# Attention's causal mask: from a TensorE matmul per block to a VectorE add in PSUM

## The chip, the cores and the metric

The kernel runs on one core of one Trainium2 chip. The metric is the device time of one execution in microseconds (us). A core has TensorE (PE in the rows; its weight loads are PEld), VectorE (DVE), ScalarE (ACT), GpSimd (POOL) and the sync engine (SP), each with a queue of its own that runs in order; they meet only at semaphores. TensorE writes its products into PSUM, eight banks of 128 x 512 float32; VectorE and ScalarE read and write PSUM too.

## The reference, cut to what matters

Two transformer blocks on 512 tokens of width 1024 in float32. The first is an mLSTM with a pooling branch and a feed-forward part; the second has a state-space mixer beside latent attention, and a gated feed-forward part. The change lies in that attention: 16 heads, 96 wide for queries and keys, 64 wide for values, in blocks of 128 queries.

```python
def one_block(i):
    start = i * ATTN_Q_BLOCK                      # 128 queries
    qb = lax.dynamic_slice_in_dim(q, start, ATTN_Q_BLOCK, axis=1)
    s = jnp.einsum('bqhd,bkhd->bhqk', qb, k).astype(jnp.float32) * scale
    qpos = start + jnp.arange(ATTN_Q_BLOCK)
    s = jnp.where(qpos[:, None] >= key_pos[None, :], s, -jnp.inf)
    p = jax.nn.softmax(s, axis=-1).astype(v.dtype)
    return jnp.einsum('bhqk,bkhd->bqhd', p, v)
```

Only the 128 x 128 block on the diagonal is cut by the mask; blocks left of it are whole, and blocks right of it are not computed.

## The kernel before, in words

The program is written by hand: every engine has one function with its instructions in order, and a wait stands ahead of each instruction that needs one. Most of the time is dense products in which a float32 operand is split into a high and a low part (`three`, lines 1384 to 1386). Between the latent projections and the product `mla` stands the attention stage.

A head is four query blocks i = 0 to 3, with 128, 256, 384 and 512 keys. Block i has bank i of PSUM. Each engine walks through the heads:

- TensorE, `scores(hd)`: for each block one matmul of queries by keys (line 1795; the profile shows a float32 matmul as two) and one bf16 matmul of an identity by the mask `causal16`, 0 or -1e30, added to the diagonal 128 columns (line 1796). The second one tells `s3_done`. A block waits for `p3_made` of the head before, since its bank must be free.
- VectorE, `maxima(hd)`: for each block it waits for `s3_done`, takes the row maxima out of PSUM (line 1284) and scales them to a bias (line 1285), which tells `max_made`. The helper `do` makes each instruction wait for the one ahead of it.
- ScalarE: per block the exponential out of PSUM into `p3`, with its row sum (`p3_made`); then, for the head before, three copies of the turned probabilities out of banks 4 to 6 into `pt` (`pt_made`).
- VectorE again: the reciprocals of the row sums, two blocks at a time (line 1295). The second waits for the exponential of block 3. They stand ahead of `maxima` of the next head.
- GpSimd scales `p3` by them (line 1375); TensorE turns the scaled probabilities (`turn_probabilities`, line 1807, ten 128 x 128 transposes a head) one head later, and multiplies them with the values for two heads together (`weighted_values`, line 1820, 16 matmuls a pair) into bank 7.
- In every second head VectorE copies bank 7 out ahead of `maxima` (line 1300) and splits the copy behind it (lines 772 and 773).

TensorE's order in a step is scores of this head, values of an earlier pair (odd steps from 3), turning of the head before. The mask tiles were made early in the program and are in SBUF.

Of the kernel before, what the change touches and what calls it, by code (L numbers as in the profile page):

```python
# [17 lines left out]
P = 128  # L18
# [9 lines left out]
QH, QK, NOPE, ROPE, VD = 16, 96, 64, 32, 64  # L28
# [45 lines left out]
def build(nc, x_d, slabs_d, ada_d, cols_d, gate_w_d, pool_w_d, consts_d, inv_d, rope_d, qkg_d, out_d):  # L74
    f32, f32r, bf16 = mybir.dt.float32, mybir.dt.float32r, mybir.dt.bfloat16
    ALU, ACT, AX = mybir.AluOpType, mybir.ActivationFunctionType, mybir.AxisListType
# [3 lines left out]
    def at(name, shape, dt, offset):  # L80
        return nc.alloc_sbuf_tensor_at(name, [P] + shape, dt, offset=base + offset)
# [16 lines left out]
    ident16, causal16 = mask16[:, 0, :], mask16[:, 1, :]  # L98
# [81 lines left out]
    q2 = at("q2", [QH, S], f32, 64 * K)  # L180
    k2 = at("k2", [QH, S], f32, A)
# [35 lines left out]
    banks = [nc.alloc_psum_tensor(f"bank{n}", [P, S], f32) for n in range(8)]  # L217
    sems = {}

    def sem(name):  # L220
        if name not in sems:
            sems[name] = nc.alloc_semaphore(name)
        return sems[name]
# [20 lines left out]
    def spans(back):  # L244
        out, used = [], 0
        for j in range(TOK):
            lo, hi = (0, P * (j + 1)) if back else (P * j, S)
            out.append((j, lo, hi, used))
            used += hi - lo
        return out  # L250
# [41 lines left out]
    with block:  # L292
# [464 lines left out]
        def _(dve):  # L757
            do = Steps(dve, "dve_step")
# [520 lines left out]
            def maxima(hd):  # L1279

                for i, lo, hi, used in spans(1):
                    dve.wait_ge(sem("s3_done"), TOK * hd + i + 1)
                    top, bias = (mx[:, hd % 2, n, i:i + 1] for n in range(2))
                    do(dve.tensor_reduce(top, banks[i][:, 0:hi], AX.X, ALU.max))
                    do.tell(dve.tensor_scalar(bias, top, q_scale[:, TOK * (hd // HU) + i, hd % HU:hd % HU + 1], -1.0,
                                              ALU.mult, ALU.mult), "max_made", TOK * hd + i + 1)

            maxima(0)
            for step in range(QH + 2):
                if step < QH:  # L1290
                    hd = step
                    for half in range(2):
                        totals = mx[:, hd % 2, 2, 2 * half:2 * half + 2]
                        dve.wait_ge(sem("p3_made"), TOK * hd + 2 * half + 2)
                        do.tell(dve.reciprocal(totals, totals), "totals_inverted", 2 * hd + half + 1)  # L1295
                pair = step // 2 - 1 if step >= 2 and step % 2 else None
                if pair is not None:

                    dve.wait_ge(sem("pv3_done"), pair + 1)
                    do.tell(dve.tensor_copy(ao[:], banks[7][:]), "pair_taken", pair + 1)  # L1300
                if step + 1 < QH:
                    maxima(step + 1)
                if pair is not None:

                    do.tell(split(att[:, 2 * pair, :], att[:, 2 * pair + 1, :], ao[:]), "att_made", pair + 1)
# [73 lines left out]
        def _(pe):  # L1379
# [410 lines left out]
            def scores(hd):  # L1790
                for i, lo, hi, used in spans(1):
                    if hd:

                        pe.wait_ge(sem("p3_made"), TOK * (hd - 1) + i + 1)
                    pe.matmul(banks[i][:, 0:hi], q2[0:QK, hd, P * i:P * i + P], k2[0:QK, hd, 0:hi], start=True, stop=False)
                    pe.matmul(banks[i][:, P * i:hi], ident16, causal16, start=False, stop=True)\
                      .then_inc(sem("s3_done"), 1)

            def turn_probabilities(hd):
# [26 lines left out]
            for step in range(QH + 2):  # L1826
                if step < QH:
                    scores(step)
                if step >= 3 and step % 2:
                    weighted_values((step - 3) // 2)  # L1830
                if 1 <= step <= QH:
                    turn_probabilities(step - 1)
# [108 lines left out]
```

## Time and profile before

| what | before |
|---|---|
| median of three runs | 1797.9 us (1797.38 to 1799.38) |
| the profiled execution's own time | 1797.68 us |
| its span, first to last instruction | 1795.8 us |
| mean granted TensorE clock | 0.973 of full |
| busy: PE / PEld / DVE / ACT / POOL | 94% / 74% / 63% / 38% / 4% |
| chain that ended last: PE / DVE / ACT | 78% / 11% / 6% |
| attention stage, first score matmul to the end of the last values | 1235.6 to 1327.9 us of the span |

The shares are means over stages with different limits, so the attention stage has to be read by itself. TensorE's busy time includes the pipeline's tail of each matmul, whose end is modelled; a PE that is shown busy need not be at its peak. An idle time in brackets is the engine's own just before the instruction, with what ended it.

### The profile page before, as it was taken

The page shows a single profiled execution, that of the slowest core. Times are in us where ns is not written, and L with a number is a line of the kernel's source. Part 1 is how long each engine was busy: PE and PEld are TensorE (multiplying, and loading weights), DVE is VectorE, ACT ScalarE, POOL GpSimd, SP SyncE. Part 2 cuts the span into 40 slices and gives each one's busy share as a digit, 9 for nine tenths or more (in the row PEclk, how much of TensorE's full clock was granted, in tenths as well). Part 3 has the DMA queues.
Part 4 walks back from the last instruction along what each step waited for, and adds up shares of the span by engine and source line. Part 5 has one row for each costly group of instructions (what it writes and reads, how often), then busy time and mean ns, then how long its engine had stood idle before and what let it go on. Part 6 is the DMA issues. An engine that isn't in the chain of part 4 may idle for free.

```text
span 1795.8 us, 19777 instructions
## 1 busy us (share of the span) xinstructions
PE 1685.9 (94%) x7727; PEld 1327.5 (74%) x7727; DVE 1132.7 (63%) x1454; ACT 682.0 (38%) x959; POOL 64.3 (4%) x88
## 2 busy tenths in 40 slices
PE   5999979999999799998999999878999799999998
PEld 2888768888888677876666788765668688888887
DVE  3888866532554558985777834565856777772374
ACT  3433413211231144337776332276841233331231
POOL 0006000000000000000000000001310000000000
PEclk8999989999999999999999999997999899999999
DMA  9444322232222131220211322210002222222222
GB/s 373 170 188 164 141 71 74 103 105 94 94 94 94 70 147 71 94 94 24 71 48 48 141 98 100 94 71 24 1 24 94 71 94 94 94 97 106 103 94 94
DMA packets 25725, 176.26 MB, mean 98 GB/s; under 512 B 2848, under 2 KB 3232, under 8 KB 4896
## 3 DMA queue, kind: packets, MB, share of 16 engines
q1 hardware_dynamic: 21744, 148.62, 23.1%
q10 hardware_dynamic: 3888, 26.38, 3.7%
q8 instruction: 61, 1.00, 0.2%
q14 instruction: 32, 0.26, 0.0%
HBM read 170.53 MB, written 4.46 MB: 97 GB/s over the span
## 4 chain that ended last, share of the span: by engine, by line
PE 78%; DVE 11%; ACT 6%; issue 2%; DMA 2%; ACTq 0%; DVEq 0%
PE bank L1384 24%; PE bank L1386 24%; PE bank L1385 24%; DVE w_lo L767 2%; ACT p L345 2%; DMA ada_chunk<-ada 2%; ACT pt L345 1%; PE bank L1820 1%; DVE p L1152 1%; ACT w_hi L345 1%; PE bank L1704 1%; PE bank L1545 1%; PE bank L1527 1%; PE bank L1679 1%; DVE rs_g L1176 1%
## 5 line engine op out<-in xcount | busy, mean ns | idle before, releaser
L1384 PE MATMUL bank<-h,w_hi 128*128 128x512 f32 x1216 | 485.1, 399 | 37.2 <-DVE h L857 14.8
L1386 PE MATMUL bank<-h,w_lo 128*128 128x512 f32 x1216 | 477.6, 393 | 0.0
L1385 PE MATMUL bank<-h,w_hi 128*128 128x512 f32 x1216 | 477.6, 393 | 0.0
L345 ACT ACTIVATE w_hi<-raw 128x2048 fp32r<-128x2048 f32 x130 | 249.3, 1918 | 374.2 <-DMA raw<-slabs 370.6
L767 DVE TENSOR_TENSOR w_lo<-raw,w_hi 128x2048 fp32r<-128x2048 f32 x130 | 298.0, 2292 | 60.1 <-ACT w_hi L345 55.4
L1384 PEld LDWEIGHTS bank<-h,w_hi 128*128 128x128 f32 x1216 | 231.6, 190 | 92.5 <-issue 39.9
L1385 PEld LDWEIGHTS bank<-h,w_hi 128*128 128x128 f32 x1216 | 231.3, 190 | 48.7 <-issue 1.0
L1386 PEld LDWEIGHTS bank<-h,w_lo 128*128 128x128 f32 x1216 | 230.8, 190 | 49.1
L1384 PE MATMUL bank<-a_hi,w_hi 128*128 128x512 f32 x432 | 168.9, 391 | 1.9 <-DVE a_lo L773 1.9
L1385 PE MATMUL bank<-a_lo,w_hi 128*128 128x512 f32 x432 | 168.7, 391 | 0.0
L1386 PE MATMUL bank<-a_hi,w_lo 128*128 128x512 f32 x432 | 168.6, 390 | 0.0
L345 ACT ACTIVATE p<-bank,nac_col 128x128 f32<-128x128 f32 (+2 forms) x224 | 92.7, 414 | 23.4 <-PE bank L1667 16.4
L1384 PEld LDWEIGHTS bank<-a_hi,w_hi 128*128 128x128 f32 x432 | 81.4, 188 | 19.3 <-DVE a_lo L773 2.4
L1386 PEld LDWEIGHTS bank<-a_hi,w_lo 128*128 128x128 f32 x432 | 81.5, 189 | 17.0
L1385 PEld LDWEIGHTS bank<-a_lo,w_hi 128*128 128x128 f32 x432 | 81.5, 189 | 17.0
L792 DVE SCALAR_TENSOR_TENSOR x<-bank,mod,x 128x512 f32<-128x512 f32 x24 | 18.0, 751 | 120.2 <-PE bank L1386 120.1
L345 ACT ACTIVATE fpad<-bank 128x512 f32<-128x512 f32 x44 | 26.4, 600 | 158.5 <-PE bank L1386 156.1
L1375 POOL TENSOR_SCALAR p<-p,mx 128x128 f32<-128x128 f32 (+1 forms) x64 | 33.1, 532 | 1109.2 <-DVE mx L1295 1109.1
L1044 DVE TENSOR_TENSOR asq<-relu 128x512 f32<-128x512 f32 x32 | 22.2, 693 | 74.9 <-ACT relu L345 74.9
L1328 DVE SCALAR_TENSOR_TENSOR facc<-fpad,cols,facc 128x512 f32<-128x512 f32 x88 | 66.2, 752 | 3.1
L345 ACT ACTIVATE relu<-bank 128x512 f32<-128x512 f32 x32 | 19.2, 600 | 126.0 <-PE bank L1386 126.0
L1152 DVE TENSOR_TENSOR p<-p,sm 128x1280 f32<-128x1280 f32 x32 | 47.8, 1492 | 20.7 <-ACT p L345 20.2
(324 smaller groups left out, 2238.0 us busy)
## 6 DMA issues: line engine op xcount, KB each, us to landing
raw<-slabs SPq DMA_DIRECT2D x130, 1024.0 KB, 4.8
ada_chunk<-ada ACTq DMA_DIRECT2D x24, 1024.0 KB, 7.1
x<-x_in SPq DMA_DIRECT2D x4, 1024.0 KB, 8.6
spill_x<-x SPq DMA_DIRECT2D x1, 2048.0 KB, 7.1
x<-spill_x SPq DMA_DIRECT2D x2, 1024.0 KB, 4.9
out<-x SPq DMA_DIRECT2D x8, 256.0 KB, 2.0
inv<-inv ACTq DMA_DIRECT2D x1, 1024.0 KB, 7.0
gw<-gate_w SPq DMA_DIRECT2D x1, 512.0 KB, 20.3
```

What stands on the lines that cost most here:

```text
L345: return act.activation(out, in_, f, **kw)
L767: do.tell(dve.tensor_tensor(w_lo[:, n % SLOTS, :], raw[:, n % SLOTS, :], w_hi[:, n % SLOTS, :].bitcast(f32), ALU.subtract), "w_split", n + 1)
L792: ins = dve.scalar_tensor_tensor(x[:, m, :], bank[:], mod[:, gate + m:gate + m + 1], x[:, m, :], ALU.mult, ALU.add)
L1044: do.tell(dve.tensor_tensor(asq[:], relu[:, t % 2, :], relu[:, t % 2, :], ALU.mult), "relu_used", 16 * half + t + 1)
L1152: do.tell(dve.tensor_tensor(p2[hd % 4][:], p2[hd % 4][:], sm[:], ALU.mult), "p2_made", hd + 1)
L1176: do(dve.reciprocal(rs_g[:, g, :], rs_g[:, g, :]))
L1328: ins = dve.scalar_tensor_tensor(acc, pad[:, tap:tap + S], col("convf_w", TAPS_F * tile + tap), acc, ALU.mult, ALU.add)
L1375: pool.tensor_scalar(part, part, total, 1.0, ALU.mult, ALU.mult).then_inc(sem("p3_scaled"), 1)
L1384: pe.matmul(out, w[0], a[0], start=start, stop=False)
L1385: pe.matmul(out, w[0], a[1], start=False, stop=False)
L1386: return pe.matmul(out, w[1], a[0], start=False, stop=stop)
L1527: last = pe.matmul(banks[bank][:, first:first + hi - lo], qk[:, 4 + head, P * j:P * j + P], qk[:, head, lo:hi], start=True, stop=True)
```

## The change

The matmul of identity by mask goes, and the score matmul ends the group and tells `s3_done`. VectorE adds the mask tile to the diagonal 128 columns in the bank, in place, ahead of the row maxima. It is an instruction of its own, followed by a wait for itself.

```diff
@@ maxima(hd), VectorE
                     dve.wait_ge(sem("s3_done"), TOK * hd + i + 1)
                     top, bias = (mx[:, hd % 2, n, i:i + 1] for n in range(2))
+                    do(dve.tensor_tensor(banks[i][:, P * i:hi], banks[i][:, P * i:hi], causal16, ALU.add))
                     do(dve.tensor_reduce(top, banks[i][:, 0:hi], AX.X, ALU.max))
@@ scores(hd), TensorE
-                    pe.matmul(banks[i][:, 0:hi], q2[0:QK, hd, P * i:P * i + P], k2[0:QK, hd, 0:hi], start=True, stop=False)
-                    pe.matmul(banks[i][:, P * i:hi], ident16, causal16, start=False, stop=True)\
+                    pe.matmul(banks[i][:, 0:hi], q2[0:QK, hd, P * i:P * i + P], k2[0:QK, hd, 0:hi], start=True, stop=True)\
                       .then_inc(sem("s3_done"), 1)
```

On TensorE, in one head's scores in the middle of the stage (q and k are the queries and keys, mask the bf16 mask tiles, p the probabilities), there stands before:

```order
L1807 MATMUL bank<-consts,p_0_172 128x128 x10
L1795 MATMUL bank<-k_155,q_154 128x128
L1796 MATMUL bank<-mask_56 128x128
L1795 MATMUL bank<-k_155,q_154 128x256
L1796 MATMUL bank<-mask_56 128x128
L1795 MATMUL bank<-k_155,q_154 128x384
L1796 MATMUL bank<-mask_56 128x128
L1795 MATMUL bank<-k_155,q_154 128x512
L1796 MATMUL bank<-mask_56 128x128
L1807 MATMUL bank<-consts,p_1_173 128x128 x10
```

and now, where the added line moves all later line numbers by one and the lost one moves them back behind the scores:

```order
L1807 MATMUL bank<-consts,p_0_172 128x128 x10
L1796 MATMUL bank<-k_155,q_154 128x128
L1796 MATMUL bank<-k_155,q_154 128x256
L1796 MATMUL bank<-k_155,q_154 128x384
L1796 MATMUL bank<-k_155,q_154 128x512
L1807 MATMUL bank<-consts,p_1_173 128x128 x10
```

Four matmuls a head are gone from TensorE and the four of scores stand side by side. On VectorE, in one head in which bank 7 is copied (mx holds maxima, biases and row sums, ao and att the copy and its split parts), there stands before:

```order
L1295 RECIPROCAL mx<-mx 128x2 x2
L1300 COPY ao<-bank 128x512
L1284 TENSOR_REDUCE mx<-bank 128x1
L1285 TENSOR_SCALAR mx<-mx,q_scale 128x1
L1284 TENSOR_REDUCE mx<-bank 128x1
L1285 TENSOR_SCALAR mx<-mx,q_scale 128x1
L1284 TENSOR_REDUCE mx<-bank 128x1
L1285 TENSOR_SCALAR mx<-mx,q_scale 128x1
L1284 TENSOR_REDUCE mx<-bank 128x1
L1285 TENSOR_SCALAR mx<-mx,q_scale 128x1
L772 CAST att<-ao 128x512
L773 TENSOR_TENSOR att<-ao,att 128x512
```

and now, up to the last block's maximum:

```order
L1296 RECIPROCAL mx<-mx 128x2 x2
L1301 COPY ao<-bank 128x512
L1284 TENSOR_TENSOR bank<-bank,mask_56 128x128
L1285 TENSOR_REDUCE mx<-bank 128x1
L1286 TENSOR_SCALAR mx<-mx,q_scale 128x1
L1284 TENSOR_TENSOR bank<-bank,mask_56 128x128
L1285 TENSOR_REDUCE mx<-bank 128x1
L1286 TENSOR_SCALAR mx<-mx,q_scale 128x1
L1284 TENSOR_TENSOR bank<-bank,mask_56 128x128
L1285 TENSOR_REDUCE mx<-bank 128x1
L1286 TENSOR_SCALAR mx<-mx,q_scale 128x1
L1284 TENSOR_TENSOR bank<-bank,mask_56 128x128
```

Between a block's wait for its scores and its row maxima stands one more VectorE instruction, four a head; the wait for `s3_done` is now the add's.

## Rows read from the trace of the kernel before

**Rows 1.** Busy time of stretches: from:to, length, engines, granted clock, DMA share, GB/s.

```profile
1235.60:1246.60 11.00, 10.96 (x28) 6.08 (x29) 5.43 (x17) 6.08 (x15) 2.08 (x4) 0.50 0.00 0
1264.56:1304.87 40.31, 39.31 (x241) 24.53 (x241) 32.49 (x93) 35.32 (x89) 16.52 (x33) 1.00 0.00 1
...
1175.00:1182.00 7.00, 3.74 (x25) 3.01 (x24) 5.34 (x8) 5.49 (x10) 0.00 (x0) 1.00 0.25 104
```

**Rows 2.** Chain that ended last, 1230 to 1345 us: start, length, what.

```profile
1254.52 2.37 PE bank L1820 x16
...
1264.56 2.37 PE bank L1820 x16
...
1268.26 0.61 ACT pt L345
...
1314.91 2.37 PE bank L1820 x16
...
1323.40 4.54 PE bank L1820 x16
```

**Rows 3.** VectorE, 1264.6 to 1304.8 us: count, busy, mean ns, idle before, releaser.

```profile
L1285 DVE TENSOR_SCALAR mx<-mx,q_scale 128x1 f32<-128x1 f32 x33 | 7.1, 214 | 1.2
L1284 DVE TENSOR_REDUCE mx<-bank 128x1 f32<-128x512 f32 x8 | 5.5, 692 | 0.8 <-PE bank L1796 0.7
...
L1295 DVE RECIPROCAL mx<-mx 128x2 f32<-128x2 f32 x16 | 2.7, 166 | 4.4 <-ACT p L345 3.9
```

**Rows 4.** Instructions in order of time around one wait of VectorE.

```profile
1266.21 0.21 DVE L1285 TENSOR_SCALAR mx<-mx,q_scale 128x1 f32<-128x1 f32 x1
...
1266.61 0.78 ACT L345 ACTIVATE p<-bank,mx,q_scale 128x512 f32<-128x512 f32 x1
...
1267.29 0.19 ACT L345 ACTIVATION_READ_ACCUMULATOR p<-bank,mx,q_scale 128x1 f32 x1
1267.58 0.17 DVE L1295 RECIPROCAL mx<-mx 128x2 f32<-128x2 f32 x1 [0.95 <-ACT p L345]
```

**Rows 5.** The same view: one mask matmul and the scores behind it.

```profile
1268.24 0.22 PE L1796 MATMUL bank<-mask 128*128 128x128 bf16 x1
...
1268.30 0.65 PE L1795 MATMUL bank<-k,q 96*128 96x256 f32 x2
```

**Rows 6.** VectorE's 128 x 128 operations over the whole span.

```profile
L957 DVE SCALAR_TENSOR_TENSOR hm<-bank,den_col,hm 128x128 f32<-128x128 f32 x16 | 5.6, 351 | 0.6
...
L1261 DVE TENSOR_TENSOR turned<-bank,q_rope 128x128 f32<-128x128 f32 x8 | 2.3, 291 | 0.3
...
L1214 DVE TENSOR_TENSOR kr_col<-k_rope 128x128 f32<-128x128 f32 x1 | 0.3, 293 | 0.0
...
L1313 DVE MEMSET mean<- 128x128 f32 x1 | 0.2, 165 | 0.1
```

**Rows 7.** VectorE at the stage's start and end, in order of time.

```profile
1237.71 0.42 DVE L1284 TENSOR_REDUCE mx<-bank 128x1 f32<-128x256 f32 x1 [0.53 <-PE bank L1796]
...
1241.13 0.69 DVE L1284 TENSOR_REDUCE mx<-bank 128x1 f32<-128x512 f32 x1 [1.11 <-PE bank L1796]
...
1246.25 0.69 DVE L1284 TENSOR_REDUCE mx<-bank 128x1 f32<-128x512 f32 x1 [0.82 <-PE bank L1796]
...
1313.71 0.29 DVE L1284 TENSOR_REDUCE mx<-bank 128x1 f32<-128x128 f32 x1
```

**Rows 8.** TensorE at both clocks: block 3 of head 0 and its mask; a later block 3.

```profile
1238.89 2.02 PE L1795 MATMUL bank<-k,q 96*128 96x512 f32 x2
...
1240.71 0.31 PE L1796 MATMUL bank<-mask 128*128 128x128 bf16 x1
...
1240.81 0.74 PE L1795 MATMUL bank<-k,q 96*128 96x128 f32 x2
...
1269.60 1.07 PE L1795 MATMUL bank<-k,q 96*128 96x512 f32 x2
```

## The prediction

> **What bounds the kernel now.** The page says TensorE, 94% busy and 78% of the chain. That holds for the dense products; the edit touches only the attention stage, so I read that stage alone, in four views.
>
> First, busy time by stretch. Over four pairs of heads, 1264.56 to 1304.87 us, TensorE is busy 39.31 of 40.31 us at the full clock and VectorE 32.49 [rows 1]. One reads a full TensorE and a VectorE with a fifth of its time to spare. Second, the chain of waits. A pair starts with its values matmuls, and these are 10.07 us apart: six periods from 1254.52 to 1314.91 [rows 2]. Between them the chain names ScalarE and TensorE, and never VectorE in these rows. By these two views an instruction added to VectorE looks half hidden.
>
> Third, VectorE by itself, which decides. In the four pairs it ran 93 instructions, 92 of which are 23 a pair: 8 maxima, 8 biases, 4 reciprocals, copy, cast and difference; one more reaches into the window. Behind each lies a gap of about 0.036 us (1.2 us idle for 33 biases, with no releaser [rows 3]). Per pair that is 8.12 us busy (32.49 / 4), 0.83 of gaps (23 x 0.036), 0.98 of waiting for ScalarE (3.9 / 4) and 0.17 of waiting for TensorE (0.7 / 4) [rows 3]. The sum, 10.1 us, is the period. So the only free time is these 1.15 us.
>
> Fourth, what the 0.98 us are. The bias of block 3 ends at 1266.42; ScalarE takes the exponential of that block from 1266.61, reads its row sum until 1267.48, and then comes VectorE's second reciprocal, 0.95 us idle [rows 4]. Behind that reciprocal stand the next head's maxima, in order. This wait begins when VectorE finishes a head, so a later VectorE meets it all the same: it is a link of VectorE's own loop (bias, exponential, reciprocal, next maxima), and nothing can be put into it, since an add for the next head stands behind the reciprocal. In the other head of a pair the cast and difference fill it. VectorE's loop is therefore as long as TensorE's now: two engines bound the stage, within 0.17 us a pair.
>
> **The change, part by part.**
>
> *Removed: 64 mask matmuls.* One starts at 1268.24 and the next scores at 1268.30: 0.06 us of TensorE each [rows 5], 0.5 us a pair, 3.8 us in the stage if TensorE alone set the pace. It does not once VectorE is slower, so at full clock I count nothing for them beyond the 0.17 us a pair by which scores no longer keep VectorE waiting. At the stage's start, where the granted clock is 0.50 [rows 1], TensorE sets the pace and the saving is real, about 0.1 us a block (a mask matmul starts at 1240.71, the next scores at 1240.81 [rows 8]); it goes into the start's term.
>
> *Added: 64 VectorE adds*, 128 x 128, float32 bank and bf16 tile in, bank out. No row before has VectorE writing PSUM, nor this mix of types. Nearest are the two-operand products out of a bank, 291 ns at the same size, and the same out of SBUF, 293 ns [rows 6]: where the operand lies makes no difference there, so I take 0.291. Bounds: 0.165, the cheapest 128 x 128 operation (a memset), and 0.692, what VectorE pays to read a whole 512-wide bank [rows 3]; in between lies 0.351, the scaled form with a bank [rows 6]. With the gap, 0.327 each. The wait for itself adds none, since the gap is measured on instructions that wait in that way too.
>
> The Trainium skill (VectorE: DVE Perf Modes, the section on the TRN2 errata) prices a VectorE operation out of PSUM at 120 cycles plus one per element at 0.96 GHz; that makes 258 ns for 128 elements, against the 291 measured here. By its figure the sum below would be some 2 us smaller; the measured row decides.
>
> *Per pair in the steady part:* 10.07 + 8 x 0.327 (2.62) - 0.17 (scores no longer late) - 0.1 = 12.4 us. The last 0.1 is ScalarE: the exponential of block 3 began 0.19 us after its bias because the one before was still running [rows 4]; with blocks further apart it starts at once. So +2.35 us a pair, over six periods +14.1.
>
> *The start* (until the first values at 1254.52). ScalarE makes pt of head 1 behind the exponentials of head 2, so the adds of heads 0 to 2 precede it. Head 0: VectorE waits for scores, 0.53 us on block 1 up to 1.11 on block 3 [rows 7], which cover adds of 0.33; nothing. Head 1: four adds, 1.31, against one wait of 0.82 [rows 7]: 0.5. Head 2: 1.31. Less about 0.4 by scores that come sooner at the low clock. I take +1.4, between 0.5 and 2.6.
>
> *The end.* Head 15's maxima start at 1313.71, 1.2 us ahead of the last steady values at 1314.91 [rows 7, 2]; half of their adds fall behind that point: +0.6, between 0.3 and 1.3. From there to 1323.40 and through the last values the chain is exponentials, scaling, turning, copies, unchanged.
>
> *Queued behind the add:* the maximum and bias of the block, so ScalarE's exponential, and by `p3_made` TensorE's scores of the next head. GpSimd has 4.1 us of work in a pair (16.52 / 4), ScalarE 8.8, TensorE some 9.3 without masks [rows 1], all under 12.4. No DMA or later stage depends on the order; everything behind the stage is shifted whole.
>
> *Sum:* 14.1 + 1.4 + 0.6 = 16.1 us. Against the profiled execution's own 1797.68 (span 1795.8 and 1.9 around it) that is 1813.8; the median of the three runs is 0.2 higher. I predict 1814.0. Each 0.01 us in the add's price is 0.6 us of time (48 adds in the six periods and about 13 of the others): 0.165 gives 1806, 0.351 gives 1817.5, 0.692 gives 1838.
>
> **The rivals.**
>
> *A. TensorE sets the pace and the adds fall into VectorE's idle time.* For: 98% busy TensorE, a chain without VectorE, 20% idle VectorE. Then 64 x 0.06 us are saved and the time is 1794, faster. Against: of the idle time 0.83 us a pair are gaps that every instruction brings along, and 0.98 is the loop through ScalarE; 2.62 us do not fit into 0.17. It would be decided by whether that wait for ScalarE shrinks as adds grow; it starts at VectorE's own last bias, so it should not. 3%.
>
> *B. The adds are partly hidden:* all 1.15 us of waiting a pair are used up. Period 10.07 + 2.62 - 1.15 = 11.5, +8.8 over six, +1.5 at the ends: 1808. A cheaper add ends in the same place. 10%.
>
> *C. A dearer add,* since it writes back into PSUM or converts the bf16 tile: 0.36 to 0.45 us gives 1818 to 1823. No row speaks against it. 13%.
>
> *D. TensorE, now idle a quarter of the time, loses its clock.* The stage's start shows what that costs: 2.02 against 1.07 us for the 512-wide scores [rows 8], and 4.54 against 2.37 for the last values [rows 2]. At half clock a pair's TensorE work is near 18.5 us (twice the 9.3); +8.5 a pair over six periods is 1849, and one or two short spells are 1 to 4 us more. Against: from 1175 to 1182 us TensorE was busy 3.74 of 7.00 us and kept a clock of 1.00 [rows 1]; here it would be busy 9.3 of 12.4, in pieces less than a head apart. 5% for a time above 1822. The Trainium skill (TensorE: Matmul & The Clock Gate, HAM oscillation) tells of matmul bursts that come back throttled after waits; it is this rival's rule, and the row on 1175 to 1182 us does not bear it out for half-busy stretches.
>
> *E. No change that shows*, by an add near nothing in cost: 2%.
>
> **How the numbers follow.** Forecast (1810 to 1818, price 0.23 to 0.36): 67%; B 10%, C 13%, D 5%, A 3%, E 2%. The range takes in B's time and most of C: 1807 to 1822. What a measurement here can tell from no change is about 0.2%, 3.6 us. Faster by more: 3% (A); within: 3% (E and a little of B); slower: 94%.
>
> **What would show it.** Right: values matmuls 12.4 us apart for six periods; adds of 0.29 us; VectorE about 10.4 us busy a pair; its reciprocal still idle 0.85 to 0.95 us once a pair; no wait of VectorE for scores in the steady part; TensorE's scores waiting for ScalarE's exponentials, at a granted clock of 1.00. Wrong: a period of 11.5 or less with that wait gone (B), adds of 0.35 or more (C), a clock of 0.50 inside the steady part (D), a period under 10 (A).

## The result and the profile after

The changed kernel takes 1815.24 us (median of four runs, 1812.98 to 1816.89) against 1798.5 us: a ratio of 1.0093, 95% interval 1.0075 to 1.011. That is 16.7 us slower; 1814.0 was forecast, with a range of 1807 to 1822. The profiled execution, the fastest of the four, took 1812.98 us, its span 1811.2: 15.3 us above the profiled execution before.

The page first: busy times and instructions by engine, and the chain that ended last.

```profile
PE 1688.9 (93%) x7663; PEld 1324.2 (73%) x7663; DVE 1151.9 (64%) x1518; ACT 681.6 (38%) x959; POOL 64.3 (4%) x88
...
PE 77%; DVE 15%; ACT 4%; DMA 2%; issue 2%; ACTq 0%; DVEq 0%; SPq 0%
```

64 matmuls are gone and 64 VectorE instructions are there. VectorE's share of the chain rose from 11% to 15%, ScalarE's fell from 6% to 4%: the chain has left one engine for another. Where it did so is seen in the starts of the values matmuls, which begin each pair of heads (TensorE in order of time: start, length, what, idle before and releaser). They answer to [rows 2].

```profile
1254.15 2.38 PE L1820 MATMUL bank<-pt,v 128*64 128x512 f32 x16 [0.55 <-ACT pt L345]
1266.21 2.37 PE L1820 MATMUL bank<-pt,v 128*64 128x512 f32 x16 [0.55 <-ACT pt L345]
1278.61 2.38 PE L1820 MATMUL bank<-pt,v 128*64 128x512 f32 x16 [0.55 <-ACT pt L345]
1291.36 4.54 PE L1820 MATMUL bank<-pt,v 128*64 128x512 f32 x16
...
1329.55 2.37 PE L1820 MATMUL bank<-pt,v 128*64 128x512 f32 x16 [0.55 <-ACT pt L345]
```

A pair took 10.04 us and now takes 12.40 (1266.21 to 1278.61). The six periods from 1254.15 to 1329.55 are 75.40 us against 60.39. One values group took 4.54 us in place of 2.37: TensorE was at half clock there.

VectorE by itself, 1266.2 to 1291.3 us (line, operation, count, busy, mean ns, idle before, releaser), and the chain of waits in one of these pairs, to be read against [rows 3] and [rows 2].

```profile
L1284 DVE TENSOR_TENSOR bank<-bank,mask 128x128 f32<-128x128 f32 x17 | 5.1, 300 | 0.6
L1285 DVE TENSOR_REDUCE mx<-bank 128x1 f32<-128x512 f32 x4 | 2.8, 691 | 0.1
L1296 DVE RECIPROCAL mx<-mx 128x2 f32<-128x2 f32 x8 | 1.3, 166 | 1.9 <-ACT p L345 1.7
```

```profile
by line: DVE mx L1285 32.1%; DVE bank L1284 22.4%; DVE mx L1286 14.3%; issue 10.3%; DVE ao L1301 5.6%; DVE att L773 5.6%; DVE mx L1296 4.2%; DVE att L772 3.5%; ACT p L345 3.4%; DVEq L1295 0.2%; ACTq L719 0.1%
```

The add takes 300 ns. VectorE waits for nothing but its own reciprocal: the 0.17 us a pair of waiting for TensorE are gone (no releaser at the 512-wide maximum). The chain of a pair is VectorE almost alone. Before, over 1264.5 to 1274.6 us, it held ScalarE's copies and exponentials, TensorE's values and turning, and no VectorE:

```profile
by line: ACT pt L345 35.7%; PE bank L1820 23.5%; issue 22.8%; ACT p L345 16.3%; PE bank L1807 5.5%
```

The wait that stays, in order of time (answers to [rows 4]):

```profile
1256.92 0.21 DVE L1286 TENSOR_SCALAR mx<-mx,q_scale 128x1 f32<-128x1 f32 x1
...
1257.22 0.78 ACT L345 ACTIVATE p<-bank,mx,q_scale 128x512 f32<-128x512 f32 x1 [0.55 <-DVE mx L1286]
1257.90 0.19 ACT L345 ACTIVATION_READ_ACCUMULATOR p<-bank,mx,q_scale 128x1 f32 x1
...
1258.19 0.17 DVE L1296 RECIPROCAL mx<-mx 128x2 f32<-128x2 f32 x1 [0.86 <-ACT p L345]
```

0.86 in place of 0.95: ScalarE now idles ahead of each exponential and starts it at once.

The granted clock, in busy time by stretch (from:to, length, PE, PEld, DVE, ACT, POOL, clock), answers to [rows 1]:

```profile
1254.15:1329.55 75.40, 63.77 (x312) 34.73 (x312) 62.77 (x186) 52.91 (x133) 23.91 (x47) 0.93 0.00 1
1266.21:1278.61 12.40, 10.04 (x52) 5.55 (x52) 10.50 (x32) 8.81 (x23) 4.12 (x9) 1.00 0.00 1
1289.30:1296.10 6.80, 6.74 (x20) 2.45 (x20) 5.00 (x18) 4.41 (x12) 3.28 (x7) 0.50 0.01 2
```

In an undisturbed pair VectorE is busy 10.50 of 12.40 us. Over the six pairs the mean clock is 0.93: there are stretches at 1.2 GHz in the middle of the stage, which the kernel before did not have.

### The profile page after: what moved, and what is told of

The parts are those of the page before. It is cut to its first block, busy times and chain, and to the rows that moved or that the text cites. A ratio compares the mean times of both kernels' runs of the same rounds, so it can differ in the third digit from the quotient of the medians.

```text
span 1811.2 us, 19713 instructions
## 1 busy us (share of the span) xinstructions
PE 1688.9 (93%) x7663; PEld 1324.2 (73%) x7663; DVE 1151.9 (64%) x1518; ACT 681.6 (38%) x959; POOL 64.3 (4%) x88
## 4 chain that ended last, share of the span: by engine, by line
PE 77%; DVE 15%; ACT 4%; DMA 2%; issue 2%; ACTq 0%; DVEq 0%; SPq 0%
PE bank L1385 24%; PE bank L1387 23%; PE bank L1386 23%; DVE w_lo L767 2%; DMA ada_chunk<-ada 2%; ACT p L345 1%; DVE mx L1285 1%; DVE p L1152 1%; ACT w_hi L345 1%; PE bank L1705 1%; DVE bank L1284 1%; PE bank L1546 1%; PE bank L1528 1%; PE bank L1820 1%; PE bank L1796 1%
## 5 line engine op out<-in xcount | busy, mean ns | idle before, releaser
L1386 PEld LDWEIGHTS bank<-a_lo,w_hi 128*128 128x128 f32 x432 | 81.5, 189 | 16.8
```

What stands on the lines that cost most here:

```text
L1386: pe.matmul(out, w[0], a[1], start=False, stop=False)
```

## The experiments

Ten kernels. In the steady part of one trace the pairs repeat to some 0.01 us, so a table of pairs says more than the total times. "pair" is the distance from one of VectorE's copies of bank 7 to the next, of which there is one a pair of heads, where no half-clock stretch lengthens it (in e3 every pair holds such a stretch); "start" is from the first scores to the first values, "stage" from the first scores to the end of the last values, all worked out from starts and ends in the one trace of each kernel.

| kernel | time, us | pair | start | stage |
|---|---|---|---|---|
| before | 1798.5 | 10.04 | 18.88 | 92.30 |
| changed | 1815.24 | 12.41 | 20.08 | 109.13 |
| e1: both masks | 1814.18 | 12.41 | 21.05 | 108.46 |
| e2: no mask | 1793.87 | 10.04 | 17.34 | 90.04 |
| e3: add twice | 1836.1 | 15.07 | 23.93 | 128.85 |
| e4: changed, more scores | 1815.32 | 12.41 | 21.91 | 109.66 |
| e5: before, more scores | 1812.04, one run | 11.91 | 25.71 | 108.04 |
| e8: before, more copies | 1805.62, one run | 10.87 | 19.72 | 98.82 |
| e9: changed, more copies | 1819.87, one run | 12.41 | 20.22 | 114.05 |
| e6: add and maximum fused | 1794.46, one run | 10.28 | 17.94 | 90.20 |
| e7: and the bias | 1790.08 | 9.68 | 16.23 | 85.15 |
| e10: e7 with a copy moved | 1788.55 | 9.59 | 15.74 | 84.44 |

**The add alone: e1_both.** The kernel before, with the add put in and the mask matmuls kept, so the mask is added twice.

```diff
                     top, bias = (mx[:, hd % 2, n, i:i + 1] for n in range(2))
+                    do(dve.tensor_tensor(banks[i][:, P * i:hi], banks[i][:, P * i:hi], causal16, ALU.add))
                     do(dve.tensor_reduce(top, banks[i][:, 0:hi], AX.X, ALU.max))
```

> The mask is added twice: TensorE keeps its mask matmuls and VectorE adds too (a masked score is -2e30 in place of -1e30). It prices the add alone, without what the removed matmuls give back. Theory V (VectorE's loop sets the pace of a pair as soon as it is longer than TensorE's): TensorE has 3 us of 12.4 a pair to spare, so the mask matmuls cost nothing: a pair takes 12.4 us and the time is that of the changed kernel, 1815 to 1816. Rival T (TensorE still sets part of the pace, so their removal gave back 0.06 us each): 64 x 0.06 = 3.8 us more than the changed kernel, 1819.

1814.18 us, ratio to before 1.0085 (1.0072 to 1.0098); the changed kernel's 1.0093 lies within. So the add costs all of it, and the matmuls' removal gives nothing back once VectorE sets the pace: the pair is 12.41 in both. T falls for the changed kernel.

**The removal alone: e2_none.** This kernel leaves the mask out altogether, so its attention is not causal.

```diff
-                    pe.matmul(..., start=True, stop=False)
-                    pe.matmul(banks[i][:, P * i:hi], ident16, causal16, start=False, stop=True)\
+                    pe.matmul(..., start=True, stop=True)\
                       .then_inc(sem("s3_done"), 1)
```

> No mask at all: the matmuls are gone and no add takes their place, so the attention is not causal. It prices the removal alone. Theory V: before, VectorE's loop is 9.9 us a pair beside TensorE's 10.07, so removing 0.5 us of TensorE gains 0.17 a pair and a little at the low-clock start: 1 to 2 us under the kernel before, 1796.5 to 1797.5. Rival T: TensorE alone sets the pace: 9.57 us a pair, 4 us under, 1794.5.

1793.87 us, ratio 0.9976 (0.9968 to 0.9985). The median lies nearer to T's number than to V's, but the pair is T's no more than V's: in order of time (TensorE's values, VectorE's second reciprocal, ScalarE's copies, the next values)

```profile
1263.59 2.37 PE L1819 MATMUL bank<-pt,v 128*64 128x512 f32 x16 [0.55 <-ACT pt L345]
...
1266.61 0.17 DVE L1295 RECIPROCAL mx<-mx 128x2 f32<-128x2 f32 x1 [1.16 <-ACT p L345]
...
1267.30 1.64 ACT L345 ACTIVATE pt<-bank 128x512 f32<-128x512 f32 x3 [0.79 <-ACT p L345]
...
1273.63 1.08 PE L1819 MATMUL bank<-pt,v 128*64 128x512 f32 x4 [0.55 <-ACT pt L345]
```

10.04 us, to the hundredth what it was with masks. TensorE was freed by half a microsecond and idles 0.55 ahead of the values; VectorE's wait grew from 0.95 to 1.16. Neither set the pace before. The gain lies outside the steady part: 1.5 us at the start and 0.6 at the end, where the last values met a shorter half-clock stretch. At the start two things differ that this run does not separate: the masks are gone while TensorE paces at half clock, and the half clock ended 7.4 us after the first scores in place of 11.0. The stage is 2.3 us shorter, nearly all of the 2.5 by which the profiled execution's span is (1793.3 against 1795.8). The median fell by 4.6, but the twelve executions lie between 1791.11 and 1800.09, at mean clocks from 0.979 down to 0.971, and what makes up the rest no trace shows. Both theories fell in their reason, and a third was needed.

**What set the pace before: e8_copy_again_before**, and the same edit on the changed kernel, **e9_copy_again_after**. The chain of [rows 2] was read again: values, turning, ScalarE's copies, its exponentials, its copies, values.

```diff
                     do(fn(place[:, S:2 * S], banks[5][:], ACT.Copy))
+                    do(fn(place[:, 2 * S:], banks[6][:, 0:256], ACT.Copy))
                     do.tell(fn(place[:, 2 * S:], banks[6][:, 0:256], ACT.Copy), "pt_made", hd + 1)
```

> The kernel before with ScalarE's third copy of a head (bank 6, 256 wide) issued twice, 0.41 us more a head. Without masks a pair still took 10.04 us, so what set the pace before is asked for. Theory S (a loop of ScalarE and TensorE sets it: values 2.37, turning 1.31, copies 1.65, four exponentials 2.97, copies 1.65, with 0.1 of signals, is 10.05): both heads' copies lie in it, so a pair becomes 10.04 + 2 x 0.41 = 10.86. Rival V2 (VectorE's loop of bias, exponential, reciprocal): 10.04, no change. Rival T (TensorE's occupancy): 10.04.

> The changed kernel with the same copy issued twice. If VectorE alone sets the pace there (theory V), the ScalarE-TensorE loop of 10.04 has 2.4 us to spare and a pair stays at 12.41 us. If loops add up across engines (rival L), it becomes 13.2.

TensorE's values in e8, in order of time:

```profile
1256.64 2.37 PE L1821 MATMUL bank<-pt,v 128*64 128x512 f32 x16 [0.91 <-ACT pt L345]
1267.51 2.37 PE L1821 MATMUL bank<-pt,v 128*64 128x512 f32 x16 [0.91 <-ACT pt L345]
1278.39 2.37 PE L1821 MATMUL bank<-pt,v 128*64 128x512 f32 x16 [0.91 <-ACT pt L345]
```

10.87 a pair, against 10.86 by theory S and 10.04 by the others: before, a loop of ScalarE and TensorE set the pace, with every copy in it. On the changed kernel the one pair of values groups with no half-clock stretch between them (1283.54 to 1295.95) stayed at 12.41, so that loop has room there. The other pairs were 12.05 to 14.29, with half-clock stretches in them; this single run is 4.6 us above the changed kernel's median, and its time is no evidence on the copies.

**TensorE's room: e4_scores_again_after and e5_scores_again_before.** The same two score matmuls issued twice.

```diff
+                    if i in (1, 2):
+                        pe.matmul(banks[i][:, 0:hi], q2[0:QK, hd, P * i:P * i + P], k2[0:QK, hd, 0:hi], start=True, stop=True)
                     pe.matmul(banks[i][:, 0:hi], q2[0:QK, hd, P * i:P * i + P], k2[0:QK, hd, 0:hi], ...)
```

> The changed kernel with the score matmuls of blocks 1 and 2 issued twice (the second writes the same values): 0.43 + 0.64 us more TensorE work a head, 2.1 a pair, 11.4 of 12.4, and it comes before the scores are told. Theory V: VectorE stays the bound, a pair takes 12.4 us, and TensorE, which idles less, keeps its full clock: 1813 to 1815, not above the changed kernel. Rival L (the latency from scores through maxima and exponential to the next scores sets the pace, not VectorE's occupancy): 1.07 us a head more, 2.1 a pair, 1831.

> The kernel before with the score matmuls of blocks 1 and 2 issued twice, the same 1.07 us a head that cost the changed kernel nothing. TensorE's own work in a pair is then 9.8 + 2.1 = 11.9 us, above the loop of ScalarE and TensorE (10.04) and VectorE's (9.72), so by theory S with TensorE close behind a pair takes 11.9 to 12.0 us and the profiled execution some 14 us more than before. If TensorE had room beside that loop (its busy time of 9.8 being only modelled ends), a pair stays under 11.5.

2.1 us more work a pair cost the changed kernel nothing: 1815.32, a ratio of 1.0091 (1.0078 to 1.0104). On the kernel before it cost 1.87 a pair. e5's values, in order of time:

```profile
1261.09 2.37 PE L1822 MATMUL bank<-pt,v 128*64 128x512 f32 x16
1273.00 2.37 PE L1822 MATMUL bank<-pt,v 128*64 128x512 f32 x16
1284.91 2.37 PE L1822 MATMUL bank<-pt,v 128*64 128x512 f32 x16
```

No idle time stands before them any more: TensorE sets that pace, 11.91, which less 2.1 makes its own work before 9.8 a pair. L falls with e4: scores that come a microsecond later delay nothing; VectorE's own loop, its instructions and the one wait for its reciprocal, sets the changed kernel's pace and not the path from the scores through a block. e4 says something on the clock too (busy time by stretch, four pairs):

```profile
1268.84:1318.50 49.66, 46.87 (x242) 28.58 (x242) 42.07 (x125) 35.29 (x89) 16.52 (x33) 1.00 0.00 1
```

With TensorE filled the clock stays at full speed in the steady part. The four executions of e4 were all granted 0.976 in the mean, those of the changed kernel 0.969 to 0.974. Yet the time is no better: in the two traces the six periods are 1.3 us shorter and the start, at half clock for its first 5.1 us with the same matmuls in it, 1.8 us longer.

**Is it linear: e3_twice.** The add line issued twice.

```diff
+                    do(dve.tensor_tensor(banks[i][:, P * i:hi], banks[i][:, P * i:hi], causal16, ALU.add))
                     do(dve.tensor_tensor(banks[i][:, P * i:hi], banks[i][:, P * i:hi], causal16, ALU.add))
```

> The changed kernel with the add issued twice on each diagonal block. Theory V: eight more instructions of 0.300 + 0.036 us a pair, 2.69 us, all on the loop: 15.1 us a pair, +16.1 over the six periods and +2.5 at start and end: 1834, between 1831 and 1837. Rival B (adds partly hidden): the second add would cost as much as the first or more, and the first less than 2.69, which the two differences show. Rival D (TensorE's clock): at 9.3 us of work in 15.1 it runs at half clock throughout, 18.5 us a pair, 1850 and more.

1836.1 us (ratio 1.021, 1.0197 to 1.0223), 20.9 above the changed kernel where the first add cost 16.7. No pair of it is free of half-clock stretches, so its values groups lie 14.38 to 15.35 us apart; VectorE's own copies of bank 7 keep a steady step through them:

```profile
1279.51 0.69 DVE L1302 COPY ao<-bank 128x512 f32<-128x512 f32 x1
1294.59 0.69 DVE L1302 COPY ao<-bank 128x512 f32<-128x512 f32 x1
1309.66 0.69 DVE L1302 COPY ao<-bank 128x512 f32<-128x512 f32 x1
```

15.07 us is 2.66 above 12.41, of the 2.69 worked out; that is 0.33 an add. The first add had raised the pair by only 2.37. The difference, 0.29, is what VectorE had to spare: its own loop before was 12.41 - 2.66 = 9.75 (the later expectations have 9.72, with the 2.69). e2 shows the same room: there VectorE waits 1.16 us for its reciprocal, against 0.86 where it sets the pace. Rival B is true to that extent and no further. The half-clock stretches did not last: D's 1850 did not come.

**A version that beats both: e6_fused, e7_fused_bias, e10_fused_bias_copy.** VectorE has a reducing instruction that adds a second operand, scales, writes and reduces in one go. The mask operand is a tile with 384 zero columns ahead of the causal ones.

```diff
 e6
-                    do(dve.tensor_tensor(banks[i][:, P * i:hi], banks[i][:, P * i:hi], causal16, ALU.add))
-                    do(dve.tensor_reduce(top, banks[i][:, 0:hi], AX.X, ALU.max))
+                    do(dve.tensor_tensor_reduce(banks[i][:, 0:hi], banks[i][:, 0:hi], wide_mask[:, S - hi:], 1.0, -3e38, ALU.add, ALU.max, top))
 e7: q_scale is made negative, the exponential takes scale=-1.0, and the bias line goes too
+                    do.tell(dve.tensor_tensor_reduce(banks[i][:, 0:hi], banks[i][:, 0:hi], wide_mask[:, S - hi:],
+                                                     q_scale[:, TOK * (hd // HU) + i, hd % HU:hd % HU + 1], 3e38, ALU.add, ALU.min, bias),
+                            "max_made", TOK * hd + i + 1)
 e10, ahead of maxima(step + 1), with TensorE waiting for pt6_made too
+                    dve.wait_ge(sem("p3_turned"), step)
...
+                    do.tell(dve.tensor_copy(pt[(step - 1) % 2][:, 2 * S:], banks[6][:, 0:256]), "pt6_made", step)
```

> The add and the maximum in one reducing instruction a block, with the bias still an instruction of its own; no mask matmuls. In the version that also makes the bias a 128-wide block took 0.45 us from the start of the reducing form to the start of the next instruction, against 0.33 for a plain maximum: 0.12 to 0.13 more a block, 1.0 a pair. Theory V: VectorE's loop becomes 9.72 + 1.0 = 10.7, above the ScalarE-TensorE loop, so a pair takes 10.7 us: between before (10.04) and the changed kernel (12.41). If the reducing form's accumulator read runs beside the next instruction, the loop stays under 10.04 and a pair at 10.04.

> The mask on VectorE without an instruction more: add, scaling by the negative score scale and the minimum over the row are one reducing instruction per block (a mask tile with 384 zero columns ahead of the causal ones), which also makes the bias; ScalarE's exponential then takes its input times -1. Two instructions a block become one. Theory V with S: VectorE's loop falls from 9.72 us by about 2.0 (eight biases of 0.25) plus what the reducing form costs over a plain maximum, and the loop of ScalarE and TensorE stays: 10.04 a pair, so the time is that of no mask at all, 1793 to 1796. If the reducing form costs 0.3 us or more over a maximum, a pair is above 10.1 and the time above 1797.

> The same, and the third copy of a head (bank 6) moves from ScalarE to VectorE, ahead of the next head's maxima. Theory S: the loop of ScalarE and TensorE loses 2 x 0.41 us: 9.2; TensorE's own work, 9.3 and a little waiting, is next: 9.4 to 9.7 a pair, some 3 us less than without the move, 1789 to 1792. Rival V2: VectorE, whose loop becomes longer by 2 x 0.46, sets the pace: above 10.0, 1795 or more.

In e6 a 128-wide block goes like this on VectorE, in order of time:

```profile
1267.61 0.30 DVE L1287 CUSTOM_DVE_ANT_0 bank<-bank,wide_mask 128x128 f32<-128x128 f32 x1
1267.83 0.14 DVE L1287 DVE_READ_ACCUMULATOR2_ANT mx<- 128x1 f32 x1
1268.00 0.21 DVE L1288 TENSOR_SCALAR mx<-mx,q_scale 128x1 f32<-128x1 f32 x1
1268.25 0.43 DVE L1287 CUSTOM_DVE_ANT_0 bank<-bank,wide_mask 128x256 f32<-128x256 f32 x1
```

0.39 us from the reducing form to the bias, against 0.33 for a plain maximum: about 0.065 more a block, and 9.75 + 8 x 0.065 = 10.27 a pair, measured 10.28. The expectation of 10.7 took the form with a scale out of memory, which is dearer (0.45 in e7). So most of the add's price, 0.33 a block, is that of one more instruction, and not of the adding.

e7 is at 1790.08 us, ratio to before 0.9951 (0.9939 to 0.9964), and its pair is 9.68, below the 10.04 that was expected to stay. The loop of ScalarE and TensorE got shorter by the way. Its exponentials no longer read their scale out of memory, and they take less time (ScalarE, e7; line, operation, count, busy, mean ns, idle before):

```profile
L346 ACT ACTIVATE p<-bank,mx 128x512 f32<-128x512 f32 x8 | 5.5, 687 | 0.3
...
L346 ACT ACTIVATE p<-bank,mx 128x128 f32<-128x128 f32 x9 | 3.3, 368 | 0.3
```

The short one in the kernel before, in the same view:

```profile
L345 ACT ACTIVATE p<-bank,mx,q_scale 128x128 f32<-128x128 f32 x8 | 3.7, 459 | 0.3
```

459 ns became 368, and the long one's 0.78 us [rows 4] became 687 ns: 0.09 less each, and four of them lie in the loop, 10.04 - 4 x 0.09 = 9.68. The sum fits; no run changes the scale alone. e10 reaches 1788.55, ratio 0.9942 (0.9929 to 0.9956), with a pair of 9.59. Which engine sets this pace is not shown: VectorE, which has taken the copy over, waits for nothing but 0.77 us of the reciprocal in one head of a pair, but TensorE is busy 28.25 of 28.78 us over three pairs and the chain passes through both. VectorE's rows in order of time:

```profile
1273.18 0.17 DVE L1297 RECIPROCAL mx<-mx 128x2 f32<-128x2 f32 x1 [0.77 <-ACT p L346]
1273.38 0.69 DVE L1302 COPY ao<-bank 128x512 f32<-128x512 f32 x1
1274.10 0.42 DVE L1307 COPY pt<-bank 128x256 f32<-128x256 f32 x1
1274.56 0.36 DVE L1286 CUSTOM_DVE_ANT_0 bank<-bank,wide_mask,q_scale 128x128 f32<-128x128 f32 x1
```

## Why the prediction was right, and where it was not

**The forecast's mechanism held.** VectorE sets the pace of the changed kernel: e4, e9 and e1 loaded TensorE and ScalarE with up to 2.1 us a pair without moving 12.41, and e3 loaded VectorE and moved it by the full price.

**The period's end is right, its beginning was misread.** 10.07 + 2.62 - 0.17 - 0.1 = 12.42 was forecast and 12.41 measured. But the step "VectorE's loop is therefore as long as TensorE's now: two engines bound the stage, within 0.17 us a pair" failed. There were three limits: the ScalarE-TensorE loop at 10.04 (e8), TensorE's work at 9.8 (e5), VectorE's loop at 9.75 (e3, and e6, whose 10.28 comes out of it). The chain of waits had shown the first one, with no VectorE in it, and the sum that filled VectorE's period to the last 0.1 us was taken for proof against it. An engine whose busy time, gaps and waits add up to the period need not set it: a wait for another engine, counted in full as part of its loop, held slack. Here the slack was 0.29 us a pair, close to the 0.27 that the forecast took off as 0.17 and 0.1; the size was right, and what the pace was before was not.

**The add's price** was 300 ns, not 291, and 0.333 with its gap, not 0.327. So the pair is 10.04 + 2.66 - 0.29 = 12.41: the first term was 0.03 too high, as one of the six periods before was 10.19, the second 0.04 too low and the third 0.02 too low, and these small misses cancel. The estimate of 258 ns by the Trainium skill's figure (VectorE: DVE Perf Modes, the section on the TRN2 errata) is further off than the row of a product out of a bank; the measured 300 decides.

**The ends.** Start: +1.4 forecast, +1.2 measured (20.08 against 18.88), though in another way. In the kernel before the low clock lasted until 1246.6, in the changed one until 1238.1 and again from 1248.3 to 1251.7, 7.4 us in place of 11.0; e1, whose low clock lasted until 1248.1, has +2.2. So the forecast's number came near here by luck. End: +0.6 forecast, 9.11 against 8.49 measured.

**The sum.** Six periods +15.0 (14.1 forecast), start +1.2, end +0.6: 16.8, and the stage is 16.83 us longer. The profiled span is only 15.4 longer, as the first scores came at 1234.07 in place of 1235.64, by work that the edit does not touch; in the twelve traces they come between 1234.07 and 1236.98. Some 0.9 us of the stage's 16.8 is lost clock, which the forecast left out. That the median came within 1.3 us of 1814.0 is therefore in part luck; what made the other three executions 1 to 4 us longer than the profiled one no trace shows, though their mean clocks, 0.969 to 0.972 against 0.974, were lower.

**The clock: D was put too low, and "at a granted clock of 1.00" was wrong.** The six periods hold 0.9 us more than six times 12.41 (75.40 against 74.46). VectorE's copies lie 12.40 to 12.47 us apart but for 12.80 and 13.26 around the stretch at 1.2 GHz from 1289.3 to 1296.1. Before it fell there, TensorE waited 0.25 to 0.58 us at a time for ScalarE. The kernels in which TensorE idles most in the steady part (changed, e1, e3, e9, by 1.9 to 2.9 us a pair) have such stretches there; before, e2, e4 to e8 and e10, in which it idles 0.9 us a pair or less, have none. e4 is the test, one trace of it: it adds nothing but matmuls to the changed kernel, and the stretches are gone. The [rows 1] line at 1175 to 1182 us, half busy at full clock, was one stretch and was taken for a rule. The Trainium skill (TensorE: Matmul & The Clock Gate, HAM oscillation) tells of bursts that come back throttled after waits for DMA; the trace of the changed kernel agrees in that the clock falls again between matmuls that wait, here for ScalarE and for 0.8 us at most. D's short spells, 1 to 4 us, did come; its 1849 did not.

**The rivals else.** A fell with e1; B holds for 0.29 us a pair (e3); C fell: 0.300; E fell. Removing the matmuls was counted at nothing in the steady part, and e1 and e2 both bear that out.

## What to carry to other kernels

Before an instruction is moved to an engine with idle time, find what that engine's loop costs by itself: double one of its instructions and see by how much the period moves. The first one added pays all but the slack, and here the slack was 0.29 us of a 10 us period on an engine that was a fifth idle. Where the work has to go to that engine, fold it into an instruction that is there already: an add of its own cost 0.33 us a block, the same add inside a reducing instruction about 0.065.

## What the runs showed of the hardware

- A VectorE add of a bf16 tile into a float32 bank, in place, took 300 ns at 128 x 128, 7 to 9 more than the two-operand forms of [rows 6].
- VectorE's reducing form with a second operand took 0.39 us to the next instruction at 128 columns with a constant scale, and 0.45 with a scale out of memory; the accumulator is read by an instruction of its own, 142 ns, that begins before the first one ends.
- ScalarE's exponential was some 90 ns shorter with a constant scale than with one out of memory (368 against 459 ns at 128 columns).
- TensorE ran at 1.2 GHz in short stretches (6.8 us at 1289.3 in the changed kernel) in four kernels (changed, e1, e3 and e9, where it idles 1.9 to 2.9 us a pair), though no single wait of its matmuls in the changed kernel's steady part is longer than 0.8 us; the kernel before, idle 0.25 us a pair, had none in that part.
